# Feeding the experts' weight slabs to TensorE unsplit, in two column halves, through fourteen slots

**Profile.** How to read it: one execution, slowest core, us unless ns; L and a number is a source line. 1 busy time by engine, 2 the same in 40 slices (tenths; PEclk the granted TensorE clock), 3 DMA queues, 4 the chain that set the end, 5 groups by cost and what they waited for, 6 DMA issues and landing times.

```text
span 1523.9 us, 17344 instructions
## 1 busy us (share of the span) xinstructions
PE 1470.5 (96%) x6721; PEld 1074.2 (70%) x6721; DVE 1201.9 (79%) x1246; ACT 1028.8 (68%) x1068; POOL 194.1 (13%) x102
## 2 busy tenths in 40 slices
PE   5999999999969999999999999999999999999997
PEld 4877799888756676667666767666767666666665
DVE  4767577777668888888888888888888888888886
ACT  4655566365446777777777777777777777777774
POOL 2000001221201111111112111112111112111111
PEclk9999999999979999999999999999999999999998
DMA  8443354343548999999999999999999999999994
GB/s 256 166 140 123 114 185 177 121 164 101 182 165 295 375 394 386 386 388 383 373 382 389 390 395 384 370 382 392 388 386 388 376 379 386 387 389 381 377 373 178
DMA packets 136521, 470.38 MB, mean 309 GB/s; under 512 B 7540, under 2 KB 7616, under 8 KB 136368
## 3 DMA queue, kind: packets, MB, share of 16 engines
q1 hardware_dynamic: 134736, 464.02, 81.8%
q0 software_dynamic: 1696, 5.17, 1.3%
HBM read 468.12 MB, written 1.05 MB: 308 GB/s over the span
## 4 chain that ended last, share of the span: by engine, by line
PE 79%; DMA 9%; DVE 7%; ACT 3%; issue 2%; POOL 1%; DVEq 0%; SPq 0%; ACTq 0%
PE pt L1015 27%; PE pt L1010 17%; PE pu L646 15%; DMA work<-in_w_gate_up 7%; PE pu L684 5%; PE pu L986 3%; PE pt L1028 2%; DVE w_lo L1906 2%; PE pb L956 2%; DMA work<-in_w_down 1%; PE pt L710 1%; PE pb L1049 1%; PE pa L1041 1%; DVE deep_lo L1906 1%; ACT w_hi L1388 1%
## 5 line engine op out<-in xcount | busy, mean ns | idle before, releaser
L1906 DVE TENSOR_TENSOR w_lo<-raw,w_hi 128x2048 fp32r<-128x2048 f32 x142 | 323.3, 2285 | 52.3 <-ACT w_hi L1388 52.2
L1388 ACT ACTIVATE w_hi<-raw 128x2048 fp32r<-128x2048 f32 x142 | 269.8, 1911 | 42.4 <-DMA raw<-in_w_gate_up 29.7
L1015 PE MATMUL pt<-w_hi,part_b 128*128 128x512 f32 x576 | 246.7, 428 | 0.0
L1010 PE MATMUL pt<-raw,part_b 128*128 128x512 f32 x512 | 240.4, 592 | 0.0
L1015 PE MATMUL pt<-w_lo,part_b 128*128 128x512 f32 x576 | 225.4, 391 | 0.0
L625 POOL TENSOR_TENSOR w_lo<-work,w_hi 128x2048 fp32r<-128x2048 f32 x24 | 109.7, 4571 | 705.7 <-ACT w_hi L1388 705.7
L646 PE MATMUL pu<-w_hi,part_a 128*128 128x512 f32 x512 | 169.7, 404 | 7.3 <-DVE w_lo L1504 5.4
L1504 DVE TENSOR_TENSOR w_lo<-raw,w_hi 128x2048 fp32r<-128x2048 f32 x56 | 128.7, 2317 | 49.0 <-ACT w_hi L1133 49.0
L1010 PEld LDWEIGHTS pt<-raw,part_b 128*128 128x128 f32 x512 | 96.8, 189 | 82.2 <-issue 76.7
L1911 DVE TENSOR_TENSOR summed<-pt,other_half 64x512 f32<-64x512 f32 x128 | 88.2, 689 | 65.7 <-ACT other_half L1398 64.4
L1015 PEld LDWEIGHTS pt<-w_lo,part_b 128*128 128x128 f32 x576 | 108.4, 188 | 31.5 <-issue 11.5
(11 more groups left out here) (304 smaller groups left out, 2658.1 us busy)
## 6 DMA issues: line engine op xcount, KB each, us to landing
raw<-in_w_gate_up SPq DMA_DIRECT2D x192, 1024.0 KB, 10.1
raw<-in_w_down SPq DMA_DIRECT2D x64, 1024.0 KB, 11.4
raw<-in_w_in SPq DMA_DIRECT2D x40, 1024.0 KB, 5.1
gate_s<-in_w_gate_up SPq DMA_DIRECT2D x32, 1024.0 KB, 10.1
work<-in_w_gate_up SPq DMA_DIRECT2D x32, 1024.0 KB, 11.5
gate_s<-in_w_down SPq DMA_DIRECT2D x32, 1024.0 KB, 11.3
work<-in_w_down SPq DMA_DIRECT2D x32, 1024.0 KB, 8.7
raw<-in_w_o_ssd SPq DMA_DIRECT2D x8, 1024.0 KB, 5.1
```

Of the source, the lines that this page charges most:

```text
L1010: mm = pe.matmul(pt[:, b, :], operand[:, k, :].bitcast(F32), in_rows[slot_of(s)][:, kk, N * b:N * (b + 1)], start=opens, stop=last and kk ...
L1015: mm = pe.matmul(pt[:, b, :], operand[:, k, :], ring[q].rearrange("p a n -> p (a n)")[:, cols], start=opens and part == 0, stop=last and k ...
L1388: act.activation(ring_hi[ring_of(to, s)], slots[slot_of(s)], ACT.Copy).then_inc(hi_ready, 1)
L1906: dve.tensor_tensor(ring_lo[q], slots[slot_of(s)], ring_hi[q], ALU.subtract).then_inc(lo_ready, 1)
```

**Timings so far.**

| | before |
|---|---|
| time, median of 3 runs | 1526.23 us (1525.57 to 1527.48) |
| profiled execution, its own time | 1525.65 us |
| its span | 1523.9 us |
| mean granted TensorE clock | 0.989 |
| PE busy | 1470.5 us (96%) |
| DVE busy | 1201.9 us (79%) |
| ACT busy | 1028.8 us (68%) |
| POOL busy | 194.1 us (13%) |
| DMA moved, mean rate | 470.38 MB, 309 GB/s |

**Task.**

```python
def expert_block(args):
    xblk, e = args
    gu = jnp.matmul(xblk, w_gate_up[e]) + b_gate_up[e]        # [rows, 1024] x [1024, 2048]
    g = jnp.minimum(gu[:, 0::2], SWIGLU_LIMIT)
    u = jnp.clip(gu[:, 1::2], -SWIGLU_LIMIT, SWIGLU_LIMIT)
    act = (u + 1.0) * (g * jax.nn.sigmoid(SWIGLU_ALPHA * g))
    return jnp.matmul(act, w_down[e]) + b_down[e]             # [rows, 1024] x [1024, 1024]
...
yb = lax.map(expert_block, (xb, block_expert)).reshape(n_rows, d)
return jnp.zeros((t, d), h.dtype).at[buf_tok].add(yb * buf_w[:, None].astype(h.dtype))
```

**Change tried.** No slab is split: each goes to TensorE as float32. TensorE's columns hold the 64 rows once, not as two parts. Of each 1024-column slab, the first 512 columns go through columns 0 to 63 of the array and the other 512 through columns 64 to 127, in alternate matmuls, into the two halves of one output bank. The bias, the activation and the down result follow that layout, and the combining takes each half from its own 64 partitions. ScalarE's, VectorE's and GpSimd's splitting and the adding of halves are gone. The freed memory, with the places that the mixers leave, gives fourteen slots, taken in turn; each slot's first load waits until the mixers are done with its place.

```diff
...
-        slots = [raw[:, q, :, :] for q in range(RAW + 1)] + [gate_s[:, :, :].rearrange("p t (k n) -> p (t k) n", n=N), w(H2, 2048, 4)]
+        slots = [raw[:, RAW, :, :], raw[:, LAST[0], :, :], beyond_rows[:, 0, :, :], beyond_rows[:, 1, :, :],
+                 gate_s[:, :, :].rearrange("p t (k n) -> p (t k) n", n=N), raw[:, LAST[1], :, :], raw[:, LAST[2], :, :]]
+        slots += [freed[:, RING * part + q, :, :] for q in LAST for part in range(2)] + [w(H2, 2048, 4)]
         in_rows = [a.rearrange("p (k u) n -> p k (u n)", k=2) for a in slots]
...
+        def loads_of(i, j, s, extra):
+            at = slot_of(i, j, s, extra)
...
-                    if is_native(held):
-                        sp.wait_ge(slab_used, used_through(i, j, held))
-                    elif is_pooled(held):
-                        sp.wait_ge(pooled_lo, pooled_through(i, j, held))
+            def first_free(at):
+                if at == 0:
+                    sp.wait_ge(turn_out, TURNS[("z", G - 1)] + 2)
+                elif at in (2, 3):
+                    sp.wait_ge(slab_used, LAST_WOS + 2)
+                elif at == 4:
+                    sp.wait_ge(mixed_ready, 2)
+                elif at in (1, 5, 6):
+                    sp.wait_ge(lo_ready, MIXER_SLABS - RAW + 1 + (1, 5, 6).index(at))
+                elif at < SLOTS - 1:
+                    sp.wait_ge(slab_used, MIXER_SLABS - RAW + 1 + (at - 7) // 2)
+                else:
+                    sp.wait_ge(turn_out, len(TURN_SPLIT))
+                    sp.wait_ge(h2_split, NT)
+            def expert(i, j, e, extra):
+                for s in range(SLABS):
+                    at = slot_of(i, j, s, extra)
+                    if not extra and e * SLABS + s < SLOTS:
+                        first_free(at)
                     else:
-                        sp.wait_ge(lo_ready, low_through(i, j, held))
-                    if n == 3:
-                        sp.wait_ge(turn_out, TURNS[("z", G - 1)] + 2)
-                    if n == 4:
-                        sp.wait_ge(mixed_ready, 2)
-                    if n == 5:
-                        sp.wait_ge(turn_out, len(TURN_SPLIT))
-                        sp.wait_ge(h2_split, NT)
...
-                pool.wait_ge(hi_ready, split_through(i, j, POOLED))
-                pool.wait_ge(pooled_lo, i * TURNED + (j + 1))
-                q = ring_of(j, POOLED)
-                pool.tensor_tensor(ring_lo[q], slots[slot_of(POOLED)], ring_hi[q], ALU.subtract).then_inc(pooled_lo, 1)
-            pool.wait_ge(cleared, 3)
-            pool.nop().then_inc(pooled_lo, 1)
...
             def combine(i, j):
-                pe.wait_ge(d_lo, i * (2 * TURNED) + (2 * j + 2))
+                pe.wait_ge(d_lo, i * TURNED + (j + 1))
                 for t in range(NT):
-                    for hf in range(2):
-                        for part in range(2):
-                            mm = pe.matmul(pu[:, 2 * t + hf, :], p_rt[:, (j - 1) % 2, P * t:P * (t + 1)],
-                                           d_parts[:, part, N * hf:N * (hf + 1)], start=False, stop=True,
-                                           skip_group_check=True)
-                    mm.then_inc(combined, 1)
+                    for part in range(2):
+                        for b in range(2):
+                            rows = slice(ROWS * b, ROWS * (b + 1))
+                            mm = pe.matmul(pu[:, 2 * t + b, :], p_rt[rows, (j - 1) % 2, P * t:P * (t + 1)],
+                                           d_parts[rows, part, 0:N], start=False, stop=True, skip_group_check=True)
...
-                def slab(s, operand, first, done=None):
-                    for b in range(2):
-                        first(b)
-                        if b == 0 and is_native(s):
-                            pe.wait_ge(slot_in[slot_of(s)], loads_of(i, j, s))
-                        elif b == 0 and is_pooled(s):
-                            pe.wait_ge(pooled_lo, pooled_through(i, j, s))
-                        elif b == 0:
-                            pe.wait_ge(lo_ready, low_through(i, j, s))
-                        last = s % 4 == 3
-                        for kk in range(2):
-                            k = 2 * ROW_BLOCKS[s % 4] + kk
-                            cols = slice(D * kk + N * b, D * kk + N * (b + 1))
-                            opens = s == 8 and kk == 0
-                            if is_native(s):
-                                mm = pe.matmul(pt[:, b, :], operand[:, k, :].bitcast(F32), in_rows[slot_of(s)][:, kk, N * b:N * (b + 1)],
-                                               start=opens, stop=last and kk == 1)
-                            else:
-                                q = ring_of(j, s)
-                                for part, ring in enumerate((ring_hi, ring_lo)):
-                                    mm = pe.matmul(pt[:, b, :], operand[:, k, :], ring[q].rearrange("p a n -> p (a n)")[:, cols],
-                                                   start=opens and part == 0, stop=last and kk == 1 and part == 1)
-                        if last and b == 0:
-                            mm.then_inc(gu_out if s < 8 else dn_out, 1)
-                    mm.then_inc(slab_used, 1)
+                def slab(s, operand):
+                    bank = (j + s // 4) % 2
+                    at = slot_of(i, j, s, shift)
+                    pe.wait_ge(slot_in[at], loads_of(i, j, s, shift))
+                    for kk in range(2):
+                        k = 2 * (s % 4) + kk
+                        for b in range(2):
+                            mm = pe.matmul(pt[ROWS * b:ROWS * (b + 1), bank, :], operand[:, k, :], in_rows[at][:, kk, N * b:N * (b + 1)],
+                                           start=s == 8 and kk == 0, stop=s % 4 == 3 and kk == 1, skip_group_check=True)
...
+                                mm.then_inc(tile_done[b], 1)
                 def opening(u):
-                    def first(b):
-                        if u == 0:
-                            pe.wait_ge(down_read, i * (2 * TURNED) + (2 * j + b + 1))
...
-                def hi_part(to, s):
-                    act.wait_ge(slot_in[slot_of(s)], loads_of(i, to, s))
-                    act.wait_ge(slab_used, used_through(i, to, ring_before(to, s)))
-                    act.activation(ring_hi[ring_of(to, s)], slots[slot_of(s)], ACT.Copy).then_inc(hi_ready, 1)
...
-                def half(u, b):
-                    if u == 0 and b == 0:
-                        act.wait_ge(d_lo, i * (2 * TURNED) + (2 * j + 2))
-                    if b == 0:
-                        act.wait_ge(gu_out, i * (2 * TURNED) + (2 * j + u + 1))
-                    else:
-                        act.wait_ge(slab_used, used_through(i, j, 4 * u + 3))
-                    act.activation(other_half[ROWS * b:ROWS * (b + 1), :], pt[ROWS * (1 - b):ROWS * (2 - b), b, :],
-                                   ACT.Copy).then_inc(half_ready, 1)
...
+                def down_hi():
+                    act.wait_ge(grow_ready, i * TURNED + (j + 1))
+                    for b in range(2):
+                        act.wait_ge(combined[b], i * (NT * TURNED) + NT * (j + 1))
+                        act.wait_ge(tile_done[b], done_through(i, j, SLABS - 1))
+                    act.activation(d_parts[:, 0, 0:N], pt[:, j % 2, :], ACT.Identity,
+                                   bias=zero[:, 0:1], scale=g_row[:, j % 2:j % 2 + 1]).then_inc(d_hi, 1)
...
-                    dve.wait_ge(hi_ready, split_through(i, to, s))
-                    q = ring_of(to, s)
-                    dve.tensor_tensor(ring_lo[q], slots[slot_of(s)], ring_hi[q], ALU.subtract).then_inc(lo_ready, 1)
-                def summing(u, b):
-                    dve.wait_ge(half_ready, i * (4 * TURNED) + (4 * j + 2 * u + b + 1))
-                    at = slice(ROWS * b, ROWS * (b + 1))
-                    dve.tensor_tensor(summed[at, :], pt[at, b, :], other_half[at, :], ALU.add).then_inc(sum_read, 1)
-                gu = summed[:, :].rearrange("p (f two) -> p f two", two=2)
                 def clamps(u):
-                    dve.wait_ge(sum_read, i * (4 * TURNED) + (4 * j + 2 * u + 2))
+                    for b in range(2):
+                        dve.wait_ge(tile_done[b], done_through(i, j, 4 * u + 3))
+                    gu = pt[:, (j + u) % 2, :].rearrange("p (f two) -> p f two", two=2)
                     dve.tensor_scalar(gm[:, :], gu[:, :, 0], LIMIT, None, ALU.min).then_inc(gm_ready, 1)
...
-                    dve.wait_ge(at_hi, i * (2 * TURNED) + (2 * j + u + 1))
-                    hi_ = actT[:, 4 * u:4 * u + 4, 0:ROWS].rearrange("p (h m) r -> p h m r", h=2)
-                    lo_ = actT[:, 4 * u:4 * u + 4, ROWS:P].rearrange("p (h m) r -> p h m r", h=2)
-                    dve.tensor_tensor(lo_, pa[:, 256 * u:256 * (u + 1)].rearrange("p (m h r) -> p h m r", m=2, h=2),
-                                      hi_, ALU.subtract).then_inc(at_lo, 1)
...
```

(194 more changed lines are left out.)

164 lines of the change are left out of this document (46 added, 118 removed).

**Outcome.** Run time went down by 6.0%.

| | before | after |
|---|---|---|
| time, median | 1526.86 us (4 runs, 1525.57 to 1529.92) | 1436.05 us (4 runs, 1435.48 to 1436.57) |
| ratio, 95% interval | | 0.9402 [0.9386, 0.9419] |
| span of the profiled execution | 1523.9 us | 1434.5 us |

The kernel is 5.98% faster, 90.8 us. The first table of the page after: busy time, share of the span and instructions of each engine.

The account below looks back on a forecast made before the run. With TensorE's halves overlapping, weight transfers were to bound the expert stage: 465 + 958 + 2 + 12 gives a 1437 us span, plus 2 us about 1439. Predicted: 1440 us, range 1418 to 1482.

Parts of the forecast that it names:

- That the two column halves run at once, so that a slab costs about 1.72 us: Expert stage, TensorE: a slab's four-instruction halves overlap, so it costs about 1.72 us instead of 3.44, 20.6 us per expert.
- eight short instructions to the two halves: Sign of overlap in the kernel before: L1049's eight 128-column instructions took 0.58 us together, against 0.86 at L1010's rate.
- the strongest counter-case: Expert stage: halves do not overlap, slab stays 3.44 us, expert some 45 us, about 1920 us total; chance of slower 0.10.
- About 25 us of TensorE per expert: Expert stage: 20.6 us of slabs plus about 4 us for bias, gathers, transposes and combining.
- That the weights then set the end, at about 405 GB/s: Expert stage: DMA queues sustain about 405 GB/s, so the remaining 388 MB of weights take 958 us.
- Fourteen slots put 14 slabs ahead of the stage, 370 remaining: Before 465 us: fourteen slots instead of six fill a 164 GB/s stretch, leaving about 370 of 384 slabs.
- The sum: stage start at 465, 958 us of transfers, 2 us for the last slab, 12 us to the end of the span: Whole kernel: these four terms give a span of 1437 us; 2 us from span to time give about 1439.

**Why the prediction was right, and where it was off.**

The main cause: the expert stage was bound by TensorE, busy for 198.4 of 200 us at 32.6 us per expert, and is now bound by the weight transfers at 30.8 us. With half of every slab's bytes left out the changed kernel took 1311.41 us instead of 1436.05, TensorE then needing 26.2 us per expert; and with the bytes whole the queue held 409 GB/s in every stretch of 100 or 200 us from 500 to 1400 us. The prediction was 1440 us with a range of 1418 to 1482; the time was 1436.05.

TensorE's own gain does not come from the nine slabs of an expert that were split. Two of those took 3.64 us before, 1.8 us each, and cost as much now. It comes from the three slabs that were already unsplit and used all 128 columns: 3.44 us each before and about 1.8 us now, 5 of the 6.4 us between 32.6 and 26.2. The rest is smaller products beside the slabs.

- **That the two column halves run at once, so that a slab costs about 1.72 us.** Right. It was read from eight short instructions to the two halves that took 0.58 us together in the kernel before, where the rate of the large products would have given 0.86. That is a saving of a third; that large products would overlap in full was carried over from it, and held. After the change slabs follow each other every 1.8 us where none is waited for, and with both halves sent through the same columns a slab cost 3.5 us and the kernel took 1967.09 us. That is also what the strongest counter-case, halves that do not overlap and about 1920 us, described. By the Trainium skill (TensorE: Matmul & The Clock Gate, Part 3, Packing small matmuls) matmuls at different tile positions run concurrently in the array; the 1.8 us with the halves apart and the 3.5 us with both in the same columns agree.
- **About 25 us of TensorE per expert.** 26.2 us measured, once the transfers were out of the way. A small miss in a term that does not set the end: it only has to stay below 30.8 us.
- **That the weights then set the end, at about 405 GB/s.** Right, and the rate was 409. The reading that mattered was not to take the old average of 384 GB/s for the queue's limit. It dipped to 231 where slots came free late, and the undisturbed stretches beside the dips, 418 in one of them, told what it can do. By the Trainium skill (HBM Reference, Specifications (TRN2)) a core that streams alone measures about 425 GB/s, and about 358 with both cores of a pair streaming; 409 GB/s in these one-core runs lies near the first figure.
- **Fourteen slots put 14 slabs ahead of the stage, 370 remaining.** The count was right: all fourteen are sent for by 444.75 us, and the next at 464.09. With the first loads of seven of them held back to the start of the stage the kernel took 1450.55 us, 14.5 us more. The place was off: I put the filling into the stretch of 424 to 465 us, where 164 GB/s flowed. That stretch moves only 197 GB/s after the change, and the larger part comes before it, from 380 to 424 us, at 310 instead of 174 GB/s, since the first slots take their slabs from 397.57 us on and not from 420.43. From about 450 to 464 us the queue rests, since all fourteen slots are full and none has been read.
- **The sum: stage start at 465, 958 us of transfers, 2 us for the last slab, 12 us to the end of the span.** It gave a span of 1437 us, and it was 1434.5. That the middle fits so well, 1423.97 us for the end of the last product where the sum has 1425, is in part luck: two misses cancel. At 409 GB/s the 370 slabs take 949 us, 9 less than the sum has. But the queue restarts at only 383 GB/s (465 to 500 us), and the last transfer that TensorE waits for lands at 1416.87 us, 4 us after 464.09 + 949; and from there 7.1 us of TensorE's work follow, where the sum has 2. Behind the last product 10.5 us remain where the sum has 12: of ScalarE's two steps before the combining, 0.79 and 1.07 us, one step of 0.79 us is left.

How the gain divides was not in the prediction: with the first seven slots alone the queue also ran at 409 GB/s and the kernel took 1453.07 us. So of the 90.8 us, 17 belong to the seven further slots and about 74 to the rest of the change. That rest is the unsplit products in two halves, with the step from six slots to seven and their new order, which no run took apart.

**What to carry to other kernels.**

Where two resources are both nearly full, as here TensorE busy for 198.4 of 200 us and the queue at 384 of 409 GB/s, work out the floor of each from its undisturbed stretches before pricing a change; freeing one by 20% gains only the distance to the other, here 32.6 to 30.8 us per expert. Splitting float32 into two cheap parts and using half the array for unsplit float32 compete for the same columns: with rows that fit in 64 columns, the second cost the same 1.8 us per slab here and needed no other engine. Once the queue was level, more buffers were worth only what they let the kernel load before the stage: 17 us for seven slabs of 2.56 us.

**What was not expected of the hardware.**

The order within a slab. With both row blocks sent to columns 0 to 63 first and both to columns 64 to 127 after, the slab still took 1.77 us and the kernel 1437.03 us. By the Trainium skill (TensorE: Matmul & The Clock Gate, Part 3, "What overlaps and what doesn't") matmuls start and end strictly in program order. By that rule only the seams between the halves could meet, two pairs of eight instructions, and a slab would take 6 x 0.43 = 2.6 us by estimate. The measured 1.77 us speaks against it for the order as the kernel writes it, and so does the trace: the fourth and the eighth instruction of that order start within 58 ns of each other in every slab. Whether TensorE or a later step of the build changes the order stays open.

The queue's level: 409 GB/s in every stretch of 200 us from 500 to 1300 us, with seven slots as with fourteen, while a slab's median time from issue to landing grew from about 10 us before to 18.6 us with fourteen slots and 15.8 us with seven. Those longer times are waiting in a full queue, not slower transfers. Divided by the 2.56 us of a slab they give an estimate of the slabs on their way at a time: 6.2 with seven slots, and only 7.3 with fourteen. The issuing itself became slow: five issues took 13.03 us together, where one into an idle queue took 0.37 us. With fourteen slots it is then the queue, it seems, and not the number of slots that limits how many are on their way; no run tried another count.

```profile
1375.21 13.03 SPq L457 DMA_DIRECT2D freed<-in_w_gate_up  x5
```
